# Two of the four block sums of a fast FFN group made by accumulating DMA instead of GpSimd, and VectorE's weight split moved ahead of its evacuations

**Profiler page.** The page is one execution under the profiler, slowest core; times in us unless marked ns, Lnnn a source line. Parts: engine busy times, 40 slices in busy tenths (PEclk is TensorE's granted clock), DMA queues, the critical chain, the costliest instruction groups (busy, mean ns, idle before and its releaser), DMA issues.

```text
span 2350.5 us, 30674 instructions
## 1 busy us (share of the span) xinstructions
PE 2305.7 (98%) x12379; PEld 1937.2 (82%) x12379; DVE 1407.6 (60%) x1941; ACT 975.0 (41%) x1440; POOL 601.1 (26%) x547
## 2 busy tenths in 40 slices
PE   7999999999999999999999999999999999999999
PEld 6888877888787877777888888999888778899987
DVE  6655755555424446636455336889555984688844
ACT  4322245444223447733233235444344463444432
POOL 0111523545002038810000010333010771133200
PEclk9999999999999999999999999999999999999999
DMA  8664035666223310022332335676233212677432
GB/s 293 186 199 157 1 100 168 190 188 188 96 93 105 99 58 1 1 63 81 99 99 90 99 99 162 153 188 153 81 106 91 82 37 72 176 174 182 108 98 81
DMA packets 196709, 275.94 MB, mean 117 GB/s; under 512 B 14602, under 2 KB 138055, under 8 KB 196567
## 3 DMA queue, kind: packets, MB, share of 16 engines
q1 hardware_dynamic: 164628, 210.36, 28.0%
q0 software_dynamic: 31632, 63.41, 11.6%
q10 hardware_dynamic: 306, 0.19, 0.0%
HBM read 271.82 MB, written 2.10 MB: 117 GB/s over the span
## 4 chain that ended last, share of the span: by engine, by line
PE 85%; DVE 7%; POOL 3%; issue 2%; ACT 1%; DMA 1%; ACTq 0%; SPq 0%; POOLq 0%; DVEq 0%
PE ps L707 62%; PE ps L1103 5%; PE ps L1104 5%; PE ps L1105 5%; DVE w_lo L2195 1%; DVE dsa_mask L2888 1%; POOL hg_k L3177 1%; PE ps L1229 1%; POOL nsa_p L3267 1%; PE ps L1245 1%; DVE small L2886 1%; PE ps L679 1%; DVE h_lo L2292 1%; PE ps L1219 0%; PE ps L1218 0%
## 5 line engine op out<-in xcount | busy, mean ns | idle before, releaser
L2195 DVE TENSOR_TENSOR w_lo<-w_raw,w_hi 128x1024 fp32r<-128x1024 f32 (+1 forms) x412 | 549.1, 1333 | 770.1 <-ACT w_hi L1557 768.9
L1557 ACT ACTIVATE w_hi<-w_raw 128x1024 fp32r<-128x1024 f32 (+1 forms) x418 | 438.1, 1049 | 1024.5 <-PE ps L707 834.3
L707 PE MATMUL ps<-h_hi,w_hi 128*128 128x512 f32 x1352 | 532.9, 394 | 3.9 <-DVE w_lo L2195 2.4
L707 PE MATMUL ps<-h_hi,w_lo 128*128 128x512 f32 x1352 | 526.5, 389 | 0.0
L707 PE MATMUL ps<-h_lo,w_hi 128*128 128x512 f32 x1352 | 526.3, 389 | 0.0
L707 PEld LDWEIGHTS ps<-h_hi,w_hi 128*128 128x128 f32 x1352 | 253.2, 187 | 69.9 <-DVE w_lo L2195 7.6
L707 PEld LDWEIGHTS ps<-h_hi,w_lo 128*128 128x128 f32 x1352 | 253.3, 187 | 53.9
L707 PEld LDWEIGHTS ps<-h_lo,w_hi 128*128 128x128 f32 x1352 | 253.4, 187 | 53.5 <-issue 1.7
L1103 PE MATMUL ps<-feat_t,w_hi 128*128 128x256 f32 x576 | 165.1, 287 | 7.9 <-DVE w_lo L2195 7.9
L1104 PE MATMUL ps<-feat_t,w_hi 128*128 128x256 f32 x576 | 164.7, 286 | 0.0
L1105 PE MATMUL ps<-feat_t,w_lo 128*128 128x256 f32 x576 | 164.6, 286 | 0.0
(11 more groups left out here) (440 smaller groups left out, 4164.3 us busy)
## 6 DMA issues: line engine op xcount, KB each, us to landing
w_raw<-in_ffn_w_up SPq DMA_DIRECT2D x192, 256.0 KB, 3.1
w_raw<-in_ffn_w_down SPq DMA_DIRECT2D x176, 256.0 KB, 2.9
m_raw<-in_ada_w POOLq DMA_DIRECT2D x80, 512.0 KB, 4.6
w_raw<-in_ffn_w_gate SPq DMA_DIRECT2D x54, 512.0 KB, 6.1
w_raw<-in_ffn_w_up SPq DMA_DIRECT2D x36, 512.0 KB, 5.9
w_raw<-in_ffn_w_up POOLq DMA_DIRECT2D x36, 512.0 KB, 7.5
w_raw<-in_hg_w_in SPq DMA_DIRECT2D x64, 256.0 KB, 3.0
w_raw<-in_nsa_w_in SPq DMA_DIRECT2D x40, 256.0 KB, 2.8
```

The lines of the kernel that those rows point to most:

```text
L707: ins = K.nc.tensor.matmul(out, lhsT, rhs, start=start, stop=stop)
L1557: K.nc.scalar.activation(K.half(K.hi(u), width), K.half(K.raw(u), width), ACT.Copy) \
L2195: K.nc.vector.tensor_tensor(K.half(K.lo(u), width), K.half(K.raw(u), width), hi, ALU.subtract) \
```

**Old kernel.**

| what | value |
|---|---|
| median of 3 runs | 2351.8 us (2351.57 to 2351.85) |
| profiled execution, its own time | 2351.8 us |
| its span in the trace | 2350.5 us |
| busy, share of the span | PE 98%, PEld 82%, DVE 60%, ACT 41%, POOL 26% |
| DMA | 275.94 MB, mean 117 GB/s |
| TensorE's waits for a low part at the start of the fast groups (L1103) | 7.9 us in 2 waits |
| GpSimd additions of weight blocks (L3094) | 36, 89.6 us busy in all |
| the stretch of the fast groups in ffn_c and in ffn_d | about 1466 to 1656 us and 2028 to 2219 us |

**Reference program.**

```
def swiglu(x, w_gate, w_up, w_down):
    return (jax.nn.silu(x @ w_gate) * (x @ w_up)) @ w_down

x = x + 0.5 * swiglu(rms_norm(x, ffn1_norm[l]), ffn1_w_gate[l], ffn1_w_up[l], ffn1_w_down[l])   # stage ffn_c
...                                                                                          # mixer
x = x + 0.5 * swiglu(rms_norm(x, ffn2_norm[l]), ffn2_w_gate[l], ffn2_w_up[l], ffn2_w_down[l])   # stage ffn_d
```

**Change tried.** s2 and s4 are now formed as s1 and s3 are: GpSimd issues a DMA that reads the block a11 (or a12) from HBM again and accumulates it into the chain slot, once the low part of p5 (or p6) is made. ScalarE waits for that landing in place of the addition's signal, and the loads of a11 and a12 for a later group no longer wait for the additions. In the VectorE loop the low part of unit n + 3 is made at the start of step n, ahead of the evacuations of unit n, in place of behind them. The other edits rename signals. The helper add() of gpsimd_sums and the function scalar_split are in the listing above.

```diff
--- before.py
+++ after.py
@@ -125,7 +125,7 @@
 hg_key hg_total gated_g rotated_q rotated_k pool_step
 silu hid_high
 mod_rows mod_rows_kept squares_by_vector final_step hid_scaled pool_mean
-first_copied up_part w_sum feature_raw feature_made
+first_copied up_part feature_raw feature_made feature_high feature_low
 """.split()
 
 
@@ -470,9 +470,6 @@
 LAST_READ = {"chain": "p3", "third": "p7", "a11": "p1", "a12": "p2", "a22": "p4"}
 
 
-ADDED = {"p6": "a11", "p3": "a12"}
-
-
 def fast_order():
     return [(g, p) for g in range(PLAIN_GROUPS, UP_GROUPS) for p in PRODUCTS]
 
@@ -537,9 +534,6 @@
     if type(before) is tuple:
         tag, g, name = before
         e.wait_ge(*K["w_low"].at(K.unit[tag, g, LAST_READ[name]]))
-        for product, added in ADDED.items():
-            if added == name:
-                e.wait_ge(*K["w_sum"].at((tag, g, PRODUCTS[product][0])))
     elif before is not None:
         e.wait_ge(*w_low(K, before))
 
@@ -1093,7 +1087,7 @@
         elif not opens:
             pe.wait_ge(*K["up_part"].at((tag, g, "up1" if product == "p3" else "u3")))
         if feature.startswith("t"):
-            pe.wait_ge(*K["h_low"].at((tag, feature)))
+            pe.wait_ge(*K["feature_low"].at((tag, feature)))
         pe.wait_ge(*K["w_low"].at(u))
         hi, lo = K.hi(u), K.lo(u)
         for kt in range(4):
@@ -1546,9 +1540,7 @@
         return
     act = K.act
     width, fast = K.units[u]
-    if fast is not None and fast[2] in ADDED:
-        act.wait_ge(*K["w_sum"].at((*fast[:2], PRODUCTS[fast[2]][0])))
-    elif fast is not None and fast[2] in WEIGHTS_IN:
+    if fast is not None and fast[2] in WEIGHTS_IN:
         act.wait_ge(*K.sum_landed[sum_signal(fast[1], WEIGHTS_IN[fast[2]])].at((*fast[:2], PRODUCTS[fast[2]][0])))
     else:
         act.wait_ge(*K.raw_landed[K.raw_slot(u)].at(u if fast is None else (*fast[:2], PRODUCTS[fast[2]][0])))
@@ -1817,7 +1809,7 @@
                 .then_inc(*K["feature_raw"].up((tag, kt)))
     for name in {5: ("t1",), 6: ("t3", "t2"), 7: ("t4",)}.get(u, ()):
         K.act.wait_ge(*K["feature_made"].at((tag, name)))
-        K.nc.scalar.activation(K.feat[name][:, :, 0, :], K.feat_raw[name][:, :, 1, :], ACT.Copy).then_inc(*K["h_high"].up((tag, name)))
+        K.nc.scalar.activation(K.feat[name][:, :, 0, :], K.feat_raw[name][:, :, 1, :], ACT.Copy).then_inc(*K["feature_high"].up((tag, name)))
 
 
 def scalar_fast_up(K, tag):
@@ -2542,9 +2534,9 @@
         nc.vector.tensor_tensor(K.feat_raw[name][:, :, 1, :], a, b, ALU.subtract).then_inc(*K["feature_made"].up((tag, name)))
 
     def low(name):
-        dve.wait_ge(*K["h_high"].at((tag, name)))
+        dve.wait_ge(*K["feature_high"].at((tag, name)))
         nc.vector.tensor_tensor(K.feat[name][:, :, 1, :], K.feat_raw[name][:, :, 1, :], K.feat[name][:, :, 0, :].bitcast(F32), ALU.subtract) \
-            .then_inc(*K["h_low"].up((tag, name)))
+            .then_inc(*K["feature_low"].up((tag, name)))
 
     if u == 4:
         made("t1", raw[:, 0:4, early], raw[:, 0:4, late])
@@ -2558,7 +2550,7 @@
         made("t4", raw[:, 4:8, early], K.feat_raw["t2"][:, :, 1, :])
         low("t3")
     elif u == 7:
-        dve.wait_ge(*K["h_high"].at((tag, "t2")))
+        dve.wait_ge(*K["feature_high"].at((tag, "t2")))
         low("t2")
         low("t4")
 
@@ -2584,6 +2576,8 @@
     order = fast_order()
     vector_split(K, first + 2)
     for n, (g, product) in enumerate(order):
+        if n + 3 < len(order) + SPL:
+            vector_split(K, first + n + 3)
         if product == "p5" and g > PLAIN_GROUPS:
             gated(g - 1)
         elif product == "p7" and before == "ffn_b" and g - PLAIN_GROUPS < KD:
@@ -2609,8 +2603,6 @@
             dve.wait_ge(*part(g, "gate1"))
             nc.vector.tensor_tensor(gate_buf[:, :, late], gate_buf[:, :, late], over(late, 256), ALU.mult).then_inc(*made(g, "gate2"))
             nc.vector.tensor_tensor(two(g), two(g), over(slice(0, S), S), ALU.mult).then_inc(*made(g, "scaled"))
-        if n + 3 < len(order) + SPL:
-            vector_split(K, first + n + 3)
         if g == UP_GROUPS - 1 and product in ("p4", "p3"):
             vector_hid_low(K, tag, int(product == "p3"))
     gated(UP_GROUPS - 1)
@@ -3086,20 +3078,19 @@
     def third(g):
         add(g, "s3", "a21", "third", landed(g, "third"))
 
-    def summed(g, product, after):
-
-        chain, block = K.w_raw[fast_slot(g, "chain")][:, :], ADDED[product]
-        K.pool.wait_ge(*K.raw_landed[fast_slot(g, block)].at((tag, g, block)))
-        K.pool.wait_ge(*K["w_low"].at(K.unit[tag, g, after]))
-        K.nc.gpsimd.tensor_tensor(chain, chain, K.w_raw[fast_slot(g, block)][:, :], ALU.add).then_inc(*K["w_sum"].up((tag, g, PRODUCTS[product][0])))
+    def second(g):
+        add(g, "s2", "a11", "chain", K["w_low"].at(K.unit[tag, g, "p5"]))
+
+    def fourth(g):
+        add(g, "s4", "a12", "chain", K["w_low"].at(K.unit[tag, g, "p6"]))
 
     first(PLAIN_GROUPS)
     third(PLAIN_GROUPS)
     for g in range(PLAIN_GROUPS, UP_GROUPS):
-        summed(g, "p6", "p5")
+        second(g)
         if g + 1 < UP_GROUPS:
             first(g + 1)
-        summed(g, "p3", "p6")
+        fourth(g)
         if g + 1 < UP_GROUPS:
             third(g + 1)
```

**Effect.** Slower: a run takes 3.5% more time than it did.

The changed kernel takes 2431.5 us (median; 2430.2 to 2441.0) against 2351.8 us: ratio 1.0348, 95% interval 1.0322 to 1.0375. It is 79.7 us slower, 4.4 us for each of the 18 fast groups.

A forecast was written before the change was run, and what follows sets the result against it. TensorE was taken to set the pace at 20.2 us per group; late, lengthened landings make it near 24.8. Eighteen groups at 4.5 us give 81 us on 2351.8: about 2433 us, range 2385 to 2500.

The forecast's parts named there:

- p4 waits for u3, which stands behind the low part of p3: VectorE, fast groups: p6's evacuations come behind a split awaiting s4's landing; p4, due at 1612.0, starts about 1614.3.
- GpSimd's additions cost nothing on the path: GpSimd, fast groups: the 36 removed additions of 2.40 us each were claimed to lie off the path.
- the landings of both added transfers of a group, s2 for p6 and s4 for p3, stand in one loop of 8.3 + 2 x 7.5 us: Weights' path per group: 8.3 us of ScalarE, VectorE and signals plus two landings, 23.3 us, 3.1 more than 20.2.
- landings lengthen to 8.3 us: Accumulating transfers: colliding on the DMA engines, landings go from a median of 7.5 to an estimated 8.3 us.
- the DMA engines allow 22.9 us per group at best: DMA engines, fast groups: with accumulating traffic doubled, shares sum to about 112%, 92 us of work for 82.

**Why the prediction was right: the size came out by an error each way.**

The forecast was 2433 us, slower by 81; the measured time is 2431.5, slower by 79.7.

**The main cause.** In the step of p6 VectorE now makes the low part of p3 before it empties p6's results. That low part needs ScalarE's high part, which needs the s4 sum, and the sum is now a DMA that lands some 6 us after it is issued (6.12 in one turn read from the trace). TensorE's next but one unit, p4, waits for one of the evacuated results (u3, whose evacuation reads the PSUM bank that p4 writes), and so for all of it: 18 waits, 53.6 us, and 28.1 us more of busy TensorE time, some 23 of them matmuls slowed behind the waits. With that one step's order put back, and nothing else, the kernel took 2362.3 us; with the order of all seven steps put back 2363.6; with the new order alone, s2 and s4 still GpSimd's additions, 2377.0. The kernel before took 2352.1 beside these. So the order alone costs 25 us, the transfers alone 11.5, together 80: the excess over the sum of the two is 43 us, since the order put a landing on the path that TensorE waits for.

**The step "p4 waits for u3, which stands behind the low part of p3": right.** It was forecast that p4 would start 2.3 us late in a group; the wait measured is 3.0 us in the mean.

**The step "GpSimd's additions cost nothing on the path": right in size.** VectorE's low parts became shorter (mean 1242 ns against 1333), and no wait of TensorE shrank by it beyond 0.3 us. The Trainium skill, page SBUF — State Buffer, section "SBUF: two separate sides", says that a VectorE operation with two SBUF inputs and a GpSimd operation that reads SBUF exclude each other on a shared port pair for a whole instruction; the trace agrees. Before, beside the addition of 2.40 us that started at 1603.94, a split that takes 1.22 us else took 2.79, and ended 1.1 us after the addition:

```profile
1604.64 2.79 DVE L2195 TENSOR_TENSOR w_lo<-w_raw,w_hi 128x1024 fp32r<-128x1024 f32 x1 [0.86 <-ACT w_hi L1557]
```

**The step "the landings of both added transfers of a group, s2 for p6 and s4 for p3, stand in one loop of 8.3 + 2 x 7.5 us": wrong.** In the changed kernel ScalarE waited for 18 landings of the 36 added ones, 68.7 us, and they are those of s4. In place of the s2 landing stand the units p4 and p3, slowed by the clock, and the chain from p7's split over gate1, gate2 and ScalarE's silu to the high part of p6. ScalarE works in order, so it can't make that high part before the silu is done, and the reordered split of p7 pushed gate1 and gate2 back. With the split put behind them in the step of p3, the time fell by 45 us to 2386.3. The forecast followed the weights' path alone and left out what else ScalarE and VectorE have in their queues.

**The step "landings lengthen to 8.3 us": wrong for those that count.** The added ones take 6.2 us at the median, less than the 7.5 that the older ones (for s1 and s3) showed before. It is the older ones that got longer (8.7 over the whole span).

**The step "the DMA engines allow 22.9 us per group at best": wrong.** It added busy shares to 112%; of 20.2 us that makes 22.7, and it wrote 22.9. The kernel with the new transfers and the old order moved the same bytes with a DMA share of 0.99 and 1.03 in its fast stretches, at 11.5 us over 18 groups, so 20.8 us per group. A share that can pass 1 counts the times of packets that overlap; it is no bound on the rate.

**Left out: the clock.** Behind 15 of the 18 waits (2.6 to 3.9 us each), 11 to 27 of the next 48 matmuls followed the one before by 0.21 us, the 1.2 GHz level for 256 columns (256 / 1.2 GHz = 0.213 us), and the rest by 0.12; behind the other three waits next to all went by 0.12. Over the whole of the fast groups 283 matmuls came at the slow distance against 37 before, which makes the 23 us (246 x 0.093). The granted clock was 0.91 over most of each of the two fast stages, before 1.00. The Trainium skill, TensorE: Matmul & The Clock Gate, section "What's actually happening", describes a gate that passes the 2.4 GHz clock or half of it, depending on how busy TensorE has been; the trace agrees, with 0.21 us behind most of the waits and 0.12 us else. Waits of at most 1.1 us per group, in the kernel with the new order alone, left the granted clock at 1.00. In one turn of the loop, from one u3 to the next, p4 took 4.5 us (1619.2 to 1623.7) from its start until ScalarE could write the next high part, against 3.2 (1643.8 to 1647.0) in the turn behind it, where no matmul was slowed. This is on the path, as the next high parts wait for the end of p4 and p3. No run kept TensorE busy through the waits, so the 23 us are read from the trace and not from an ablation.

The sum held because the missing clock and silu chain (too low) and the second landing and its lengthening (too high) nearly cancel: 24.8 us per group were forecast, and the measured turns, from one u3 to the next, take 24.9 in the mean. There was a slip in it too: 8.3 + 2 x 8.3 makes 24.9, and 18 times the 4.7 above 20.2 makes 85 us, not 81. The direction, and the place, would have held in any case; the size was luck in part.

**What to carry to other kernels.**

Before an in-order engine's queue is reordered, list for each of its instructions what it waits for and who waits for it: work whose input comes late (here a split fed by a DMA) must not stand ahead of an evacuation that the next matmuls wait for, and putting back one such step of seven took back 69 of 80 us. In a loop over several engines follow every entry of each queue, not the weights' path alone, and price slower matmuls behind waits of some 3 us. Two changes that cost 25 and 11.5 us alone cost 80 together, so time them both singly and together.

**What the runs showed of the hardware.**

- Behind the 18 waits of 2.6 to 3.9 us, one per turn of some 25 us, 15 had 11 to 27 of the next 48 matmuls at the 1.2 GHz level behind them, and the granted clock over most of the fast groups was 0.91. With the step of p3 put back, the 15 waits of 1.0 to 1.3 us had no slowed matmuls behind them, and two of the three of 2.5 to 3.2 us had (granted clock 0.99 in ffn_c, 1.00 in ffn_d). With the new order alone, waits of at most 1.1 us left it at 1.00.
- The added accumulating DMAs of a 512 KB block landed in 6.2 us at the median in the changed kernel, and in 6.9 with the old order of VectorE. The older ones, often issued 0.75 us behind one of them on the same queue, went from 7.5 us before to 8.7 and 9.1. A GpSimd addition of the same block took 2.40 us.
- Accumulating transfers hold the DMA engines for longer per byte: before, 35.5% of 82 us for 4.22 MB is 6.9 us per MB, against 41.4% for 10.91 MB, 3.1 us per MB, in plain ones. With the added transfers and the old order it was 6.5 (66.1% of 82 us for 8.36 MB).
- The DMA share of the profile passed 1 (1.03 at 217 GB/s), so it can't be read as a ceiling.
